# Two norms in a row folded into one scale, and eighteen DMA issues moved between queues, in a two-block transformer kernel on one core

## The chip, the core and the metric

The kernel runs on one core of a Trainium2 chip. The metric is the device time of one execution in microseconds (us), here the median of several executions. The core has a matrix engine (PE), a vector engine (DVE), a scalar engine (ACT), GpSimd (POOL) and SyncE (SP), each with an instruction queue of its own, executed in order; DMAs are issued by SP, ACT and POOL. Engines wait for each other by semaphores only.

## The reference

512 tokens of width 1024 in float32 pass through two blocks. Cut to what matters here:

```
# end of block 1
x = x + gate2 * peer(h2, ...)          # 128 tiles of 128 experts, top-16 routing in 8 heads
x = rmsnorm(x, final_g)                # norm A
# start of block 2
h = rmsnorm_2(x, ffn1_norm_2)          # norm B, on the output of norm A
x = x + 0.5 * swiglu(h, w_gate, w_up, w_down)     # FFN1
x = x + token_mixer(rmsnorm_2(x, mix_norm_2))     # attention: bias tables, lambda, "value", "qk"
x = x + 0.5 * swiglu(rmsnorm_2(x, ffn2_norm_2), ...)   # FFN2
out = rmsnorm_2(x, final_norm_2)
# rmsnorm(x, g) = x * rsqrt(mean(x*x) + 1e-6) * g
```

## The kernel before

**Layout.** `x` and all activations lie transposed: 8 tiles (`KT`) of 128 features by 512 tokens. Every product is made of three matmuls on split operands (`three`, L335 to L337: high by high, low by high, high by low). Weights come as "slabs" of 128x1024 float32 (0.5 MB) in one long `stream`: SP loads slab after slab into six `raw` slots (L1682), ACT casts it to `w_hi` (L673), and DVE, or POOL for the slabs of the queries and of the first 40 expert tiles, subtracts to get `w_lo` (L1077 on DVE, L1573 on POOL). There are three `w_hi`/`w_lo` slots, so slab k+3 can be cast only when PE is done with slab k. A call `ahead(u)` on an engine does all such work up to slab u+2.

**Order.** Each engine's program is a Python function that writes its instructions in the order in which they run; nothing else schedules. The stages in order: first block's front (to about 375 us), routing with the first expert-up tiles (375 to 650), staging of the gates (650 to 860), the tile loop over 128 expert tiles (860 to 1655), FFN1 (1659 to 2041), the projection of values, then attention (to 2330), FFN2, final norm.

**Routing stage.** Per head PE does two query slabs, five up slabs and the scores of the next head (L432). After each up slab ACT runs `gelu_out`: a gelu and one DMA issue to `gelu_scratch` (L788). After the up slabs that follow head 2, ACT also issues `bias_rows(part)` (L801), 16 times: each writes 8 maps x 16 rows x 640 floats (320 KB) of the position bias from `by_dist`, which lies in `tmp`, to DRAM. POOL's queue has the `w_lo` work of this stage and behind it the gathers of expert rows (L1626); row e+6 is gathered when DVE has used row e.

**Tile loop.** `rows_at` says which gathered rows DVE uses in which tile: the due number grows by 3.2 per tile in the first 60 tiles (the first one excepted) and by 1.1 in the others, up to 256 rows in all.

**Norms.** `square(n, k)` on ACT squares tile k of `x` for norm n, POOL adds the squares up (L1581), DVE adds the last one (`last_square`, L1097), PE sums over partitions (`norm_ones`, L370, two matmuls), ACT takes the root (`norm_root`, L700) and DVE the reciprocal (`invert`, L1092). For FFN1 the inputs are `x` times `gain_f` (the product of both gains) without the root; the scale of norm 2 (norm A) and norm 3 (norm B) comes in after the matmuls, as `rstd_2`. Norm 3 squares the x that norm 2 has already scaled (`norm_in_place`, L1410), so DVE holds back the first two pairs of FFN1's output banks until both roots are there. FFN2 has one norm there (norm 5), and its scale comes in at once.

**End of FFN1.** SP's queue has the slab loads of the value projection behind FFN1's. After the first of them it waits for the last matmul of FFN1 (`attention_place_free`), issues `mult` (L1709) and `lam_in` (L1710), and goes on with the slabs. The place of these two inputs is used by others until then. POOL waits at the same point and issues four bias loads (L1648). DVE uses `lam_in` after norm 4's last output tile.

## Time and profile before

| | |
|---|---|
| time, median of 3 runs | 2759.66 us (2754.93 to 2761.45) |
| time of the profiled execution | 2755.43 us |
| its span (first to last instruction) | 2753.5 us |
| PE busy | 2567.6 us, 93% |
| DVE, ACT, POOL busy | 1861.8, 978.4, 603.9 us |
| mean granted clock of PE | 0.976 of full speed |

A busy PE is no proof of a PE at its peak: the ends of matmuls are modelled, and at the lower clock they take longer. Where PE is idle, the row that follows the gap names what ended it, as `[8.19 <-DVE w_lo L1077]`: 8.19 us idle, ended by DVE's instruction at line 1077.

### The profile page before, as it was taken

What the parts mean: (1) busy time and instruction counts of PE and PEld (TensorE: products, weight loads), DVE (VectorE), ACT (ScalarE), POOL (GpSimd) and SP (SyncE); (2) the same over time, 40 slices, a digit from 0 to 9 for tenths busy, and PEclk for the clock granted to TensorE, in tenths of its full rate; (3) what the DMA queues carried; (4) which work ended last, traced back from release to release, by engine and by line L of the source; (5) the groups of instructions that cost most, each with busy time, mean ns of one, the idle gap of its engine ahead of it and who ended that gap; (6) DMA issues with size and microseconds to landing.
All of it is one profiled execution on the core that took longest, in us unless ns stands there. A gap on an engine that the chain in (4) does not pass through costs nothing.

```text
span 2753.5 us, 31780 instructions
## 1 busy us (share of the span) xinstructions
PE 2567.6 (93%) x12199; PEld 2156.4 (78%) x12199; DVE 1861.8 (68%) x3383; ACT 978.4 (36%) x1324; POOL 603.9 (22%) x418
## 2 busy tenths in 40 slices
PE   3996989989999999999999997999979978999997
PEld 2884779989998888888888885888857644788886
DVE  6797579878995888888888877444234646544433
ACT  2322233225774333333333334323224533423321
POOL 2400235443001545455533202000010001100000
PEclk9998999999999999999999998999989988999999
DMA  6443434666667999999999971322222210222321
GB/s 245 161 155 97 130 95 142 148 170 213 231 228 247 333 347 340 342 346 339 365 382 362 373 245 54 104 96 94 98 90 96 85 42 16 94 97 94 99 98 46
DMA packets 190375, 505.33 MB, mean 184 GB/s; under 512 B 16465, under 2 KB 83793, under 8 KB 188561
## 3 DMA queue, kind: packets, MB, share of 16 engines
q1 hardware_dynamic: 127296, 304.85, 33.2%
q0 software_dynamic: 38144, 138.43, 13.5%
q10 hardware_dynamic: 24784, 60.03, 6.9%
q8 instruction: 97, 1.59, 0.3%
q14 instruction: 54, 0.43, 0.1%
HBM read 457.37 MB, written 45.88 MB: 183 GB/s over the span
## 4 chain that ended last, share of the span: by engine, by line
PE 82%; DVE 9%; ACT 2%; issue 2%; ACTq 2%; POOL 1%; DMA 1%; DVEq 0%; SPq 0%; POOLq 0%
PE bank L335 25%; PE bank L337 25%; PE bank L336 25%; PE bank L495 3%; DVE conv L1151 3%; ACTq L801 1%; PE bank L592 1%; DVE w_lo L1077 1%; DVE ada_acc L1065 1%; PE bank L616 1%; POOL sq_sum L1581 1%; ACT w_hi L673 1%; PE bank L432 1%; PE bank L600 1%; DMA x<-x_dram 0%
## 5 line engine op out<-in xcount | busy, mean ns | idle before, releaser
L335 PE MATMUL bank<-h_hi,w_hi 128*128 128x512 f32 (+1 forms) x2336 | 879.2, 376 | 50.2 <-DVE h_lo L1119 14.8
L337 PE MATMUL bank<-h_hi,w_lo 128*128 128x512 f32 (+1 forms) x2336 | 860.7, 368 | 0.0
L336 PE MATMUL bank<-h_lo,w_hi 128*128 128x512 f32 (+1 forms) x2336 | 860.1, 368 | 0.0
L1077 DVE TENSOR_TENSOR w_lo<-raw,w_hi 128x1024 fp32r<-128x1024 f32 x423 | 524.7, 1243 | 479.6 <-ACT w_hi L673 475.8
L673 ACT CAST w_hi<-raw 128x1024 fp32r<-128x1024 f32 x480 | 502.4, 1049 | 669.1 <-PE bank L337 571.9
L335 PEld LDWEIGHTS bank<-h_hi,w_hi 128*128 128x128 f32 x2336 | 443.5, 190 | 116.3 <-issue 40.5
L336 PEld LDWEIGHTS bank<-h_lo,w_hi 128*128 128x128 f32 x2336 | 443.6, 190 | 54.6 <-issue 2.0
L337 PEld LDWEIGHTS bank<-h_hi,w_lo 128*128 128x128 f32 x2336 | 442.4, 189 | 53.6
L335 PE MATMUL bank<-w_hi,act_hi 128*128 128x512 f32 x768 | 304.5, 397 | 6.8 <-DVE act_lo L1347 6.2
L337 PE MATMUL bank<-w_hi,act_lo 128*128 128x512 f32 x768 | 299.9, 391 | 0.0
L336 PE MATMUL bank<-w_lo,act_hi 128*128 128x512 f32 x768 | 299.8, 390 | 0.0
L1626 POOL DMA_INDIRECT rows<-expert_u_rows_dram,row_idx x128 | 169.2, 1322 | 397.9 <-DVE dots L1357 328.6
L1581 POOL TENSOR_TENSOR sq_sum<-sq_sum,spare 128x512 f32<-128x512 f32 x43 | 61.3, 1426 | 848.7 <-ACT spare L683 847.1
L1626 POOL DMA_INDIRECT rows<-expert_v_dram,row_idx x128 | 162.0, 1266 | 221.9 <-DVE y_tok L1369 150.6
L335 PEld LDWEIGHTS bank<-w_hi,act_hi 128*128 128x128 f32 x768 | 144.5, 188 | 51.8 <-issue 23.5
L1573 POOL TENSOR_TENSOR w_lo<-raw,w_hi 128x1024 fp32r<-128x1024 f32 x57 | 144.2, 2535 | 154.9 <-ACT w_hi L673 154.8
L337 PEld LDWEIGHTS bank<-w_hi,act_lo 128*128 128x128 f32 x768 | 144.5, 188 | 30.8
L336 PEld LDWEIGHTS bank<-w_lo,act_hi 128*128 128x128 f32 x768 | 144.7, 188 | 28.3
L1369 DVE SCALAR_TENSOR_TENSOR y_tok<-rows,dots,y_tok 128x1024 f32<-128x1024 f32 x127 | 162.3, 1278 | 0.2
L1357 DVE CUSTOM_DVE_ANT_0 rows<-rows,h_tok 128x1024 f32<-128x1024 f32 x128 | 155.7, 1217 | 0.0
L335 PE MATMUL bank<-f_hi,w_hi 128*128 128x512 f32 x352 | 136.9, 389 | 0.0
L336 PE MATMUL bank<-f_lo,w_hi 128*128 128x512 f32 x352 | 136.9, 389 | 0.0
(225 smaller groups left out, 2762.4 us busy)
## 6 DMA issues: line engine op xcount, KB each, us to landing
raw<-expert_u_dram SPq DMA_DIRECT2D x128, 512.0 KB, 5.5
raw<-expert_v_dram SPq DMA_DIRECT2D x128, 512.0 KB, 7.3
raw<-ffn_gate_up_dram SPq DMA_DIRECT2D x88, 512.0 KB, 3.3
raw<-w_in_dram SPq DMA_DIRECT2D x52, 512.0 KB, 4.2
raw<-ada_w_dram SPq DMA_DIRECT2D x48, 512.0 KB, 4.5
g_scratch<-stage ACTq DMA_DIRECT2D x12, 2048.0 KB, 7.7
g_tile<-g_scratch SPq DMA_DIRECT2D x32, 768.0 KB, 11.7
raw<-ffn_down_dram SPq DMA_DIRECT2D x44, 512.0 KB, 3.3
```

The costliest lines, as they stand in the source:

```text
L335: te.matmul(out, a_hi, b_hi, start=start, stop=False)
L336: te.matmul(out, a_hi, b_lo, start=False, stop=False)
L337: te.matmul(out, a_lo, b_hi, start=False, stop=stop).then_inc(sm["blocks"], 1)
L495: a = te.matmul(bank[:, j * P:(j + 1) * P], hot2[:, r, j, :], hot1[:, r, j, :], start=True, stop=True)
L673: se.copy(w_hi[:, k % SPLIT_SLOTS, :], raw[:, i % RAW_SLOTS, :]).then_inc(sm["w_hi"], 1)
L1077: ve.tensor_tensor(w_lo[:, k % SPLIT_SLOTS, :], raw[:, i % RAW_SLOTS, :], w_hi[:, k % SPLIT_SLOTS, :].bitcast(F32), ALU.subtract).then_inc ...
L1151: ve.scalar_tensor_tensor(acc, src, tap, acc, ALU.mult, ALU.add).then_inc(sm[f"tap{c}"], 1)
L1357: ve.tensor_tensor_reduce(out=s, in0=s, in1=h_tok[:], scale=1.0, scalar=0.0, op0=ALU.mult, op1=ALU.add, accum_out=dots[:, n:n + 1]).then_i ...
L1369: ve.scalar_tensor_tensor(y_tok[:], s, dots[:, n:n + 1], y_tok[:], ALU.mult, ALU.add).then_inc(sm["row_used"], 1)
L1573: ge.tensor_tensor(w_lo[:, k % SPLIT_SLOTS, :], raw[:, raw_of[k] % RAW_SLOTS, :], w_hi[:, k % SPLIT_SLOTS, :].bitcast(F32), ALU.subtract). ...
L1581: ge.tensor_tensor(sq_sum[:], sq_sum[:], sq[:, k % 2, :], ALU.add).then_inc(sm["square_add"], 1)
L1626: ge.indirect_dma_start(rows[:, e % ROWS, :], None, rows_expert[kind], bass.IndirectOffsetOnAxis(row_idx[:, n:n + 1], 0)).then_inc(sm[f"ro ...
```

## The change

It has six parts. **(a)** Norms A and B become one scale for FFN1's inputs. With r the root mean square factor of norm A, the product of both factors is 1/sqrt(mean(x^2 (g^2 + eps)) + eps^2), so ACT squares `x` times sqrt(g^2 + eps) (`both_g`), and one root with bias eps^2 gives the scale. `x` itself still needs norm A's own factor before the residual is added: its squares, root and scaling (norm 3 now) are spread over the pairs 1 to 10 of FFN1. **(b)** The 16 bias writes go from ACT's queue to POOL's, behind its last `w_lo` and ahead of the first gather. **(c)** `mult` and `lam_in` go from SP's queue to POOL's, around its four bias loads. **(d)** The due numbers of rows per tile are 3.0 and 1.2. **(e)** The table of the square root is loaded ahead of the wait in `norm_root` and at the convolution's norm. **(f)** DVE waits for `cols` explicitly at the start.

```diff
+    both_g, eps_2 = gain1, gain2[:, 0:1]
@@ tensor_program, swiglu @@
-                if n == 2 and f == 0:
+                if n == 5 and f == 0:
                     norm_ones(3)
@@ scalar_program @@
-        def square(n, k):
+        def square(n, k, scale=1.0):
-        def norm_root(n, out):
+        def norm_root(n, out, bias=eps):
+            se.preload_act_table(ACT.Sqrt)
             ac.wait_ge(sm["norm_sum"], n + 1)
-            se.activation(out[:], banks_of["norm", n][:], ACT.Sqrt, scale=1.0 / D, bias=eps[:]).then_inc(sm["norm_root"], 1)
+            se.activation(out[:], banks_of["norm", n][:], ACT.Sqrt, scale=1.0 / D, bias=bias[:, 0:1]).then_inc(sm["norm_root"], 1)
...
-                part = b - 1 - UP_PER_HEAD * (BIAS_HEAD + 1)
-                if 0 <= part < 2 * BIAS_PARTS:
-                    bias_rows(part)
...
+        ac.wait_ge(sm["both_g"], 2)
+        se.activation(both_g[:], both_g[:], ACT.Sqrt, bias=eps[:]).then_inc(sm["both_g"], 1)
         for tt in range(DT):
...
-            square(2, dt)
+            square(2, dt, both_g[:, dt:dt + 1])
...
         def swiglu(f):
-                if f == 0 and n == 0:
-                    norm_root(2, rstd)
-                    for k in range(KT):
-                        ac.wait_ge(sm["x_norm"], k + 1)
-                        square(3, k)
-                if f == 0 and n == 2:
+                if n == 0:
+                    norm_root(2 if f == 0 else 5, rstd, eps_2 if f == 0 else eps)
+                if f == 0 and 1 <= n <= 4:
+                    square(3, 2 * n - 2)
+                    square(3, 2 * n - 1)
+                if f == 0 and n == 6:
                     norm_root(3, rstd_2)
...
@@ vector_program @@
+        ve.tensor_tensor(both_g[:], col("final_g", 0, KT), col("final_g", 0, KT), ALU.mult).then_inc(sm["both_g"], 1)
+        ve.memset(eps_2, EPS * EPS).then_inc(sm["both_g"], 1)
...
-                if f == 0 and n == 0:
-                    invert(2, rstd)
-                    v.wait_ge(sm["norm_inv"], 3)
-                    norm_in_place("final_g")
+                if n == 0:
+                    invert(2 if f == 0 else 5, rstd)
+                    v.wait_ge(sm["norm_inv"], 3 if f == 0 else 6)
+                both(n)
+                if f == 0 and n == 4:
                     last_square(3)
-                if f == 0 and n == 2:
+                if f == 0 and n == 6:
                     invert(3, rstd_2)
                     v.wait_ge(sm["norm_inv"], 4)
-                    ve.tensor_tensor(rstd_2[:], rstd_2[:], rstd[:], ALU.mult).then_inc(sm["inv_2"], 1)
+                if f == 0 and 7 <= n < 7 + KT // 2:
+                    for k in (2 * (n - 7), 2 * (n - 7) + 1):
+                        ve.scalar_tensor_tensor(x[:, k, :], x[:, k, :], col("final_g", k), rstd_2[:], ALU.mult, ALU.mult).then_inc(sm["x_norm"], 1)
...
@@ pool_program @@
+        po.wait_ge(sm["bias_row"], 4)
+        for part in range(2 * BIAS_PARTS):
+            kind, q = divmod(part, BIAS_PARTS)
+            some = slice(q * P // BIAS_PARTS, (q + 1) * P // BIAS_PARTS)
+            ge.dma_start(b_dram[some, kind * 8:kind * 8 + 8, :].rearrange("q m x -> m q x"),
...
         for e in range(2 * SLOTS):
             gather(e)
...
         attention_place_free(po)
+        ge.dma_start(lam_in, t["lam_in"]).then_inc(sm["att_in"], 16)
         for m in range(4):
             load_bias(m)
+        ge.dma_start(mult[:], t["mult"]).then_inc(sm["att_in"], 16)
@@ sync_program @@
-            if key == "value" and stream[i - 1][1] != "value":
-                attention_place_free(sp)
-                nc.sync.dma_start(mult[:], t["mult"]).then_inc(sm["att_in"], 16)
-                nc.sync.dma_start(lam_in, t["lam_in"]).then_inc(sm["att_in"], 16)
...
-        due += 3.2 if tile_order[i] >= KEPT_BACK and i >= 1 else 1.1
+        due += 3.0 if tile_order[i] >= KEPT_BACK and i >= 1 else 1.2
```

**The routing stage.** These are ACT's rows of the kernel before around the first two bias writes (head 3); the names are those of the program, with the semaphores that a row waits for in brackets.

```order
L673 CAST w_hi<-raw 128x1024 [waits raw_in5]
L785 ACTIVATE gelu<-bank 128x384 [waits blocks,gelu_kept3]
L788 DMA gelu_scratch<-gelu 128x384 [waits gelu]
L801 DMA bias_scratch<-tmp 8x16x640 [waits bias_row]
L673 CAST w_hi<-raw 128x1024 [waits raw_in0]
L785 ACTIVATE gelu<-bank 128x384 [waits blocks,gelu_kept0]
L788 DMA gelu_scratch<-gelu 128x384 [waits gelu]
L801 DMA bias_scratch<-tmp 8x16x640
```

In the changed kernel they stand in POOL's queue, behind the last of its 57 `w_lo` and ahead of the gathers, whose later rows wait for DVE (`row_used`):

```order
L1559 TENSOR_TENSOR w_lo<-raw,w_hi 128x1024 [waits w_hi] x57
L1627 DMA bias_scratch<-tmp 8x16x640 [waits bias_row]
L1627 DMA bias_scratch<-tmp 8x16x640 x15
L1612 DMA rows<-expert_u_rows_dram,row_idx 128x1024 [waits route]
L1612 DMA rows<-expert_u_rows_dram,row_idx 128x1024 x5
L1612 DMA rows<-expert_u_rows_dram,row_idx 128x1024 [waits row_used] x10
```

ACT's row behind a gelu's DMA is now the next slab's cast; the first six gathers stand sixteen issues later.

**The start of FFN1.** DVE's rows of the kernel before, from the slabs 2 and 3 of FFN1 to the first output of `tmp` (`spare` is `rstd_2`):

```order
L1077 TENSOR_TENSOR w_lo<-raw,w_hi 128x1024 [waits w_hi] x2
L1092 RECIPROCAL rstd<-rstd 128x512 [waits norm_root]
L1410 SCALAR_TENSOR_TENSOR x<-x,cols,rstd 128x512 [waits norm_inv]
L1410 SCALAR_TENSOR_TENSOR x<-x,cols,rstd 128x512 x7
L1097 TENSOR_TENSOR sq_sum<-sq_sum,spare 128x512 [waits square_add,square]
L1077 TENSOR_TENSOR w_lo<-raw,w_hi 128x1024 [waits w_hi] x4
L1092 RECIPROCAL spare<-spare 128x512 [waits norm_root]
L1441 TENSOR_TENSOR spare<-spare,rstd 128x512 [waits norm_inv]
L1420 TENSOR_TENSOR tmp<-bank,spare 128x512 [waits blocks,inv_2]
```

The same place in the changed kernel:

```order
L1064 TENSOR_TENSOR w_lo<-raw,w_hi 128x1024 [waits w_hi] x2
L1079 RECIPROCAL rstd<-rstd 128x512 [waits norm_root]
L1411 TENSOR_TENSOR tmp<-bank,rstd 128x512 [waits blocks,norm_inv]
L1413 TENSOR_TENSOR tmp<-bank,rstd 128x512 [waits blocks]
L1416 TENSOR_TENSOR tmp<-tmp 128x512 [waits ffn_u,ffn_silu]
L1418 TENSOR_TENSOR f_lo<-tmp,f_hi 128x512 [waits f_hi]
L1064 TENSOR_TENSOR w_lo<-raw,w_hi 128x1024 [waits w_hi] x2
```

Between the slab pairs (2, 3) and (4, 5) there were a reciprocal, eight scalings of `x` and an addition that waits for eight squares; now there are a reciprocal and the four rows of the first pair.

**The end of FFN1.** SP's rows before:

```order
L1682 DMA raw<-ffn_gate_up_dram 128x1024 [waits w_lo_dve] x44
L1682 DMA raw<-ffn_down_dram 128x1024 [waits w_lo_dve] x22
L1682 DMA raw<-w_in_dram 128x1024 [waits w_lo_dve]
L1709 DMA mult<-mult_dram 128x512 [waits blocks]
L1710 DMA spare<-lam_in_dram 128x256
L1682 DMA raw<-w_in_dram 128x1024 [waits w_lo_dve] x23
```

And POOL's rows now, where `lam_in` and `mult` stand around the four bias loads (SP's 24 loads of `w_in_dram` follow each other):

```order
L1567 TENSOR_TENSOR sq_sum<-sq_sum,spare 128x512 [waits square_add,square] x18
L1645 DMA spare<-lam_in_dram 128x256 [waits blocks,bias_out]
L1641 DMA bias<-bias_scratch 128x512 x4
L1648 DMA mult<-mult_dram 128x512
L1651 TENSOR_TENSOR h_lo<-tmp,h_hi 128x512 [waits h_hi] x2
```

The wait for FFN1's last matmul now stands in POOL's queue alone, ahead of six issues instead of four and of two `h_lo` tiles.

## Rows read from the trace of the kernel before

**Rows 1.** The page: busy time, share of the span, instructions

```profile
PE 2567.6 (93%) x12199; PEld 2156.4 (78%) x12199; DVE 1861.8 (68%) x3383; ACT 978.4 (36%) x1324; POOL 603.9 (22%) x418
```

**Rows 2.** Windows: stretch, PE, PEld, DVE, ACT, POOL busy, PE clock, DMA share, GB/s

```profile
1680.00:1720.00 40.00, 25.55 (x92) 19.77 (x91) 23.88 (x23) 12.98 (x18) 9.14 (x6) 0.79 0.16 53
2040.00:2065.00 25.00, 6.34 (x15) 3.60 (x15) 11.31 (x11) 6.12 (x8) 3.87 (x5) 0.59 0.56 205
```

**Rows 3.** Chain, routing: start, duration, what (L432: a head's scores)

```profile
426.89 1.78 PE bank L432 x16
460.43 1.78 PE bank L432 x16
496.41 1.78 PE bank L432 x16
...
608.54 1.78 PE bank L432 x16
```

**Rows 4.** Bias scratch: its DMA issues, duration ns min/median/max

```profile
L801 ACTq DMA_DIRECT2D bias_scratch<-tmp x16: 577/3852/4572, 497.4 to 609.5; - x16
L1648 POOL DMA_DIRECT2D bias<-bias_scratch x16: 536/558/668, 2041.7 to 2259.9; - x16
```

**Rows 5.** Timeline, POOL, end of routing and first gathers

```profile
654.78 0.94 POOL L1626 DMA_INDIRECT rows<-expert_u_rows_dram,row_idx  x1 [0.30 <-issue]
870.19 1.01 POOL L1626 DMA_INDIRECT rows<-expert_u_rows_dram,row_idx  x1 [214.47 <-DVE dots L1357]
```

**Rows 6.** Timeline, PE and then DVE, start of FFN1

```profile
1691.97 0.76 PE L335 MATMUL bank<-h_hi,w_hi 128*128 128x512 f32 x1 [8.19 <-DVE w_lo L1077]
...
1712.31 0.76 PE L335 MATMUL bank<-h_hi,w_hi 128*128 128x512 f32 x1 [6.26 <-DVE tmp L1420]
...
1677.89 9.48 DVE L1410 SCALAR_TENSOR_TENSOR x<-x,cols,rstd 128x512 f32<-128x512 f32 x8
...
1706.80 3.35 DVE L1092 RECIPROCAL spare<-spare 128x512 f32<-128x512 f32 x1 [4.66 <-ACT spare L700]
```

**Rows 7.** Chain, FFN1: the first matmul at the recovered clock

```profile
1696.53 0.23 PE bank L336
```

**Rows 8.** Timeline, ACT in FFN1, then ACT and DVE in FFN2

```profile
1671.42 1.05 ACT L673 CAST w_hi<-raw 128x1024 fp32r<-128x1024 f32 x1 [1.30 <-PE bank L337]
...
2387.40 1.05 ACT L673 CAST w_hi<-raw 128x1024 fp32r<-128x1024 f32 x1 [7.97 <-PE bank L337]
...
2397.59 2.36 DVE L1077 TENSOR_TENSOR w_lo<-raw,w_hi 128x1024 fp32r<-128x1024 f32 x2 [0.26 <-ACT w_hi L673]
```

**Rows 9.** Waits, SP's queue, 1990 to 2110: us, times, longest

```profile
SPq L1709 <- PE bank L337: 39.6, 1, 39.6
```

**Rows 10.** Chain from FFN1's last matmul to the value projection

```profile
2040.88 0.24 PE bank L337
...
2041.99 6.91 DMA raw<-w_in_dram
...
2059.54 1.41 DVE tmp L1106 x2
...
2061.82 0.76 PE bank L335
```

**Rows 11.** Chain, the same norm behind FFN2's last matmul

```profile
2736.82 0.24 PE bank L337
...
2744.55 0.75 DVE x L1410
```

**Rows 12.** Windows of the tile loop, columns as in rows 2

```profile
1170.00:1270.00 100.00, 99.86 (x492) 87.78 (x492) 84.09 (x107) 34.57 (x49) 54.40 (x39) 1.00 0.97 343
1500.00:1550.00 50.00, 50.00 (x222) 41.38 (x222) 43.01 (x53) 19.85 (x26) 16.39 (x15) 1.00 1.01 361
```

**Rows 13.** Timeline, ACT: first norm's table load, then end of tile loop

```profile
35.53 1.28 ACT L700 ACT_TABLE_LOAD   x1 [5.96 <-PE bank L370]
...
1654.37 0.59 ACT L906 COPY y_all<-bank 128x512 f32<-128x512 f32 x1 [0.77 <-PE bank L337]
```

More of the change, by code:

```diff
@@ L118, in program @@
     semaphores("c_sig c_act ada_step ada_sum mod gains")
-    semaphores("square square_add square_last norm_sum norm_root norm_inv scaled h_hi h_lo h_lo_pool")
+    semaphores("square square_add square_last norm_sum norm_root norm_inv scaled h_hi h_lo h_lo_pool both_g")
     semaphores("pads p_out window mixed a_out sig_out glu tap0 tap1 tap2 tap3 conv_sum centered conv_sq conv_sqsum conv_root "
@@ L750, in scalar_program @@
             se.copy(b_hi[:, c, :], tmp[:, c, :]).then_inc(sm["b_hi"], 1)
+        se.preload_act_table(ACT.Sqrt)
         ac.wait_ge(sm["conv_sqsum"], CT)
@@ L795, in q_out @@
             se.copy(q_t[:, n // 2 % 2, n % 2, :], banks_of["query", n][:]).then_inc(sm["q_out"], 1)
-        def bias_rows(part):
-            kind, q = divmod(part, BIAS_PARTS)
-            some = slice(q * P // BIAS_PARTS, (q + 1) * P // BIAS_PARTS)
-            ac.wait_ge(sm["bias_row"], 4)
-            se.dma_start(b_dram[some, kind * 8:kind * 8 + 8, :].rearrange("q m x -> m q x"),
-                         by_dist[:, kind * BIAS_L:(kind + 1) * BIAS_L].unsqueeze(1).to_broadcast([DIL_HEADS, P // BIAS_PARTS, BIAS_L])).then_inc(
-                             sm["bias_out"], 16)
         ac.wait_ge(sm["const_in"], 80)
@@ L917, in swiglu @@
                 ahead(slab_of[f"gate_up{f}", 2 * n + 1])
-                if f == 0 and n == 0:
-                    norm_root(2, rstd)
-                    for k in range(KT):
-                        ac.wait_ge(sm["x_norm"], k + 1)
-                        square(3, k)
-                if f == 0 and n == 2:
-                    norm_root(3, rstd_2)
-                if f == 1 and n == 0:
-                    norm_root(5, rstd)
-                waiting.append(n)
-                if f == 0 and n < 2:
-                    continue
-                for m in waiting:
-                    event = FT * f + m + 1
-                    ac.wait_ge(sm["ffn_g"], event)
-                    se.activation(tmp[:, m % 2 * 2, :], tmp[:, m % 2 * 2, :], ACT.Silu).then_inc(sm["ffn_silu"], 1)
-                    if m == 0:
-                        ffn_place_free(ac, f)
-                    ac.wait_ge(sm["ffn_m"], event)
-                    se.copy(f_hi[:, m, :], tmp[:, m % 2 * 2, :]).then_inc(sm["f_hi"], 1)
-                waiting.clear()
+                if n == 0:
[4 more added lines that the diff above has]
+                if f == 0 and n == 6:
+                    norm_root(3, rstd_2)
+                event = FT * f + n + 1
+                ac.wait_ge(sm["ffn_g"], event)
+                se.activation(tmp[:, n % 2 * 2, :], tmp[:, n % 2 * 2, :], ACT.Silu).then_inc(sm["ffn_silu"], 1)
+                if n == 0:
+                    ffn_place_free(ac, f)
+                ac.wait_ge(sm["ffn_m"], event)
+                se.copy(f_hi[:, n, :], tmp[:, n % 2 * 2, :]).then_inc(sm["f_hi"], 1)
             k = slab_of[f"ffn_down{f}", 0]
@@ L1120, in normed @@
                                             ALU.subtract).then_inc(sm["h_lo"], 1)
+        v.wait_ge(sm["cols_in"], 16)
         v.wait_ge(sm["c_sig"], 1)
```

25 lines of the change are left out of this document (10 added, 15 removed).

## The prediction

> **What bounds the kernel now.** I began with the page: PE is busy for 2567.6 of 2753.5 us [rows 1], so at most some 186 us are to be had from its gaps, and a change pays where PE waits or where its clock is low. Then I went through windows of the span and, where PE was not full, through the chain, the waits and each engine's timeline. Three places touch the change. At FFN1's start PE works 25.6 of 40 us at a mean clock of 0.79, and around FFN1's end 6.3 of 25 at 0.59 [rows 2]. In the routing stage the scores of successive heads stand 33.54 us apart as long as ACT writes no bias rows (426.89 to 460.43), but three heads later it is 608.54 - 496.41 = 112.13 us for three [rows 3]. Elsewhere, in the tile loop above all, PE is full (99.86 of 100 us, 50.00 of 50) [rows 12].
>
> **Part b, bias writes.** A write holds ACT's queue for 3.85 us in the median, 16 times [rows 4]. Behind it stand the next slab's cast, on which POOL's `w_lo` and then PE wait, and the next gelu. A head of 33.54 us holds two query slabs of 24 matmuls at 0.23 [rows 7], 1.8 us of scores [rows 3] and five up slabs, which leaves some 4.2 us for one of these; ACT with cast (1.05 [rows 8]), gelu, its DMA and a write is slower than that. The three heads with 15 of the writes take 112.13 - 3 x 33.54 = **11.5 us** more than undisturbed ones. The writes gone, ACT does there what it does for the heads before, and 33.54 us per head should come back. That is my value; the lower bound is half of it, if something else paces these heads too (DVE's routing is the candidate), the upper 12, with the last write.
>
> On POOL the writes cost their issues. The trace has no such write from POOL. The nearest rows are POOL's own bias loads, 0.56 us each [rows 4], also 128 runs to or from DRAM, and a gather's issue, 0.94 us [rows 5]; the farthest is ACT's 3.85 us. I take 1, near the gather: 16 us, at most 62. Behind them stand six gathers, last issued at 654.78; the next one, which waits for DVE's first row, comes at 870.19 after 214 us of rest [rows 5]. Even 62 us are covered; with 7 us for a landing (a slab's, [rows 10]) the cover ends at about 207 / 16 = 13 us an issue. Cost 0. The first reader of the written rows comes at 2041.7 [rows 4].
>
> The Trainium skill speaks against this move: its page "SBUF — State Buffer", section "SBUF: two separate sides", says that while DVE runs an operation that holds both port pairs, GpSimd can't write the descriptors of its DMAs, and the transfer starves. In the tile loop, with DVE 84% busy [rows 12], gathers are issued in time, so what the rule does under a fuller DVE no row here shows. By the rule the writes would be spread over the staging stage; what that would cost is the rival "starved" below.
>
> **Part a, FFN1's start.** PE waits 8.19 us for `w_lo` of slab 4, because DVE first scales eight tiles (9.48 us) and then waits for eight squares, and 6.26 us for the first bank, because two norms must be through [rows 6]. After each gap the matmuls go at the lower of the clock's two levels: from 1691.97 to 1696.53, 4.56 us, ten are issued [rows 6, 7], which at full clock take ten times 0.23; that is 2.3 us lost, and the same after the second gap. Sum: 8.19 + 6.26 + 2 x 2.3 = **19.0 us**.
>
> What is late next? The new order is FFN2's: one root, one reciprocal, the first pair's four DVE rows, then `w_lo` of slabs 4 and 5. In FFN2 it is 2397.59 + 1.2 (half of the two's 2.36), less 2387.40, so 11.4 us from the cast of slab 3 to `w_lo` of slab 4 [rows 8]. FFN1's cast is at 1671.42, so `w_lo` 4 is there at 1682.8, and PE stopped for it at 1691.97 - 8.19 = 1683.8 [rows 6]. One microsecond to spare, so the first gap closes wholly. The second doesn't arise, since the banks go free with the first pair. Norm 3's leftovers (eight squares, one more root with its two table loads of 1.28 [rows 13], a reciprocal of 3.35, eight scalings that took 9.48 together [rows 6]) lie over ten pairs of 48 matmuls, some 11 us each, of which ACT's two casts take 2.1 and DVE's two subtractions 2.4 [rows 8]: cost 0, up to 3 if a cast slips behind the root. In return ACT now takes a root of `both_g` right before it copies out the last tiles' sums: a table load of 1.28 and an operation on eight columns, estimated at 0.2 from that load and the copies of 0.59. ACT idled 0.77 before the last of these copies [rows 13], so 1.5 - 0.77 = **0.7 us** is lost, 1.5 if that idle doesn't help.
>
> **Part c, FFN1's end.** SP's wait of 39.6 us [rows 9] holds back the second value slab until PE ends at 2041.12; it lands 6.91 us after 2041.99, ACT casts, DVE subtracts, and only then does DVE, in its queue's order, add the last output tile to `x`, from which the norm follows; PE starts at 2061.82, after 20.7 us [rows 10]. Behind FFN2's last matmul the same norm has no such slab in front: from 2737.06 (2736.82 + 0.24) to the first use of the reciprocal at 2744.55, 7.5 us [rows 11]. From that use to PE's first value matmul it is 2061.82 - 2059.54 = 2.3 us [rows 10]. So 9.8 us in place of 20.7: **10.9 us** gained. The restart at the low clock stays, as PE has still rested. `mult` and `lam_in` are needed after norm 4's eight tiles, ten or more microseconds after PE's start; POOL issues six DMAs at 0.56 [rows 4], done at 2045, ahead of its first `h_lo`: cost 0, and up to 3 if `mult` lands late, since DVE's later `w_lo` stand behind that wait.
>
> **Part e.** Only where the table load waited is something to be had: at norm 0 it stands at 35.53 behind PE [rows 13], on the chain to the first matmul: **1.3 us**. At the other roots the load had no wait before either. The Trainium skill, page "ScalarE: Activation LUTs", section "What ACT_TABLE_LOAD costs", adds a drain of 1.38 us to a load of 1.28; by it the term would be 2.7. The row shows 1.28 for the load itself, and I go by the row.
>
> **Part d.** The first phase gets lighter for DVE (0.2 rows less per tile) where PE was full anyway: gain 0 to 2. The second phase gets 0.1 row more per tile. Its DMA engines show a share of 1.01 at 361 GB/s [rows 12]; a tile of 18 matmuls, 4.1 us, then moves 51 KB more, 12.5 GB/s. Loads come in time there today, with six slots each, so I take 0; if 361 were a ceiling, the 68 tiles would take 3.5% longer, 0.14 us each, 9.8 us. Part f costs nothing: `cols` is there before the signal that DVE waits for.
>
> **Sum.** 11.5 + 19.0 - 0.7 + 10.9 + 1.3 = 42.0 us off the span of 2753.5, so 2711.5; the profiled execution's own time was 2755.43, which gives 2713.4. It was 4.2 under the median of the three runs, whose spread is 6.5 us; against the median it is 2717.7. I say **2715**.
>
> **The rivals.**
> - *Forecast, all three gaps close:* 2715, own range 2708 to 2722. Chance 0.66.
> - *Something next in line.* Half the bias term (DVE's routing), or `w_lo` 4 late by more than its one microsecond: the gap then opens and brings the low clock, 2 + 2.3 us; or `mult` late. For it: the margin in FFN1 is one microsecond. Against: FFN2 runs that very order without a wait. 4 to 10 us given back, 2719 to 2725, chance 0.18.
> - *The tile loop turns to its DMAs* (part d): +10, 2725. For it: the share of 1.01. Against: no cast in that phase waits for a load. Chance 0.07.
> - *Part c isn't worth it:* value slabs were late, but the slabs behind them or `mult` on POOL's slower queue come late instead, so only the slab's own landing is saved, 6.9: 2719. Chance 0.04, within the second's range.
> - *Starved, and slower than before.* POOL's 16 writes get no turn while DVE is full in the staging stage, and are issued at its end, 860 us, at ACT's pace of 3.85 [rows 4]: 62 us, six gathers of 0.94 [rows 5] and 7 us of landing, so the first row is there at 935 in place of 869, and PE, whose `act_lo` stands behind that row in DVE's queue, waits 66 us. 2715 + 66 = 2781. Spread evenly instead, it costs nothing until an issue takes 13 us, and the sign turns at 13 + 42 / 16 = 15.6. For it: no row shows POOL issuing under a full DVE. Against: DVE is left free between its instructions, and the first writes fall before staging begins. Chance 0.03. (The Trainium skill's rule above is this mechanism.)
> - *More than counted:* DVE's relief in phase one and the deeper prefetch help elsewhere, 3 to 8 more, 2708. Chance 0.02.
>
> The first, the second and the fourth hold 0.88 and lie within 2708 to 2725; with the DMA case's edge I give 2706 to 2728. A measurement of this kernel tells 0.2%, 5.5 us, from nothing. Slower is the starved case alone, 0.03; within 0.2% would take a second mishap on top of one of these, 0.02; faster 0.95.
>
> **What the profile of the changed kernel would show.** Right, if the scores of heads 4 to 7 stand 33.5 us apart; if PE's rows at FFN1's start show no wait above 1 us after the first pair, with a clock of 1.0 there; if PE rests 9.8 us behind FFN1 and the chain there has no DMA; if the first norm's table load stands before PE's sum ends. POOL's writes should take about 1 us each and end by 670, the first rows be used at 865 or so. Wrong, if PE waits for DVE's rows at 870, if casts in tiles 60 to 127 wait for loads, or if slab 4 or the root of norm 3 shows up among PE's waits.

## The result: 0.3% slower, and the profile after

The changed kernel takes 2767.88 us (median of 6 runs, 2764.74 to 2772.9), the kernel before 2760.55 us in the same session (6 runs, 2754.93 to 2763.53). The ratio is 1.0031, with a 95% interval of 1.0019 to 1.0042. The prediction was 2715: wrong in sign, and 53 us off. The profiled execution took 2764.74 us, its span is 2762.9.

First the page, the row that answers to [rows 1]:

```profile
span 2762.9 us, 31782 instructions
PE 2570.1 (93%) x12199; PEld 2163.2 (78%) x12199; DVE 1865.6 (68%) x3384; ACT 982.0 (36%) x1328; POOL 608.7 (22%) x436
```

PE works 2.5 us more than before, in a span 9.4 longer: the loss is idle time. Windows show where (stretch, PE, PEld, DVE, ACT, POOL busy, PE's clock, DMA share, GB/s):

```profile
500.00:610.00 110.00, 110.00 (x608) 104.28 (x607) 105.69 (x375) 35.48 (x46) 57.28 (x24) 1.00 0.44 139
650.00:860.00 210.00, 166.96 (x1157) 165.73 (x1156) 160.21 (x437) 115.57 (x123) 6.37 (x4) 0.89 0.84 211
1696.00:1736.00 40.00, 39.48 (x171) 30.46 (x170) 30.64 (x34) 25.31 (x35) 12.66 (x9) 1.00 0.23 79
2058.00:2083.00 25.00, 16.32 (x60) 12.36 (x59) 18.57 (x24) 10.94 (x15) 6.61 (x8) 0.80 0.23 79
```

The routing stage is full, FFN1's start is full (39.48 of 40 where [rows 2] had 25.6), and FFN1's end works 16.3 of 25 us in place of 6.3. In the staging stage PE rests 43 us of 210. In the kernel before it rested 4 in the same stretch:

```profile
650.00:860.00 210.00, 205.68 (x1450) 205.18 (x1449) 192.09 (x513) 147.16 (x159) 4.50 (x5) 0.98 0.62 227
```

Cut at the same events, the two traces add up:

| stretch | before, us | after, us | difference |
|---|---|---|---|
| start to the scores at 376 | 376.43 | 376.12 | -0.3 |
| to the last scores in [rows 3] | 232.11 | 220.60 | -11.5 |
| to DVE's first used row | 261.30 | 310.89 | **+49.6** |
| tile loop, to FFN1's first matmul | 789.16 | 789.95 | +0.8 |
| FFN1, to its last matmul's end | 382.1 | 363.0 | -19.1 |
| to the first value matmul | 20.7 | 9.8 | -10.9 |
| the rest | 691.7 | 692.5 | +0.8 |

The sum is +9.4. The three large gains of the forecast are there, and one stretch takes them all back. The heads' scores (chain, as in [rows 3]) stand 33.54 us apart to the end:

```profile
496.10 1.78 PE bank L433 x16
529.64 1.78 PE bank L433 x16
563.18 1.78 PE bank L433 x16
596.72 1.78 PE bank L433 x16
```

Behind FFN1 (chain, answers to [rows 10]) no transfer is left between the last matmul and the norm:

```profile
2060.36 0.24 PE bank L338
2060.62 0.70 DVE x L1440
...
2062.85 1.11 PE bank L371 x2
...
2064.70 3.36 DVE rstd L1079
...
2070.36 0.77 PE bank L336
```

Now the staging stage. The chain there:

```profile
661.67 1.13 ACT stage L845
662.82 45.89 DMA g_scratch<-stage
708.79 1.02 ACT stage L845
...
721.76 5.63 ACTq L791
727.39 20.43 another core or an unknown queue
747.90 1.02 ACT stage L845
```

The first 2 MB chunk needs 45.89 us to land; ACT can't refill that half of its buffer until it has, and PE waits for ACT. It happens twice, for 43.3 us in all. The first line is from ACT's waits of 650 to 860 us (us in total, times, longest); the others are from the DMA view of the kernel before, 630 to 720 us (KB each, median us from issue to landing), where a chunk took 7.2:

```profile
ACT stage L845 <- DMA g_scratch<-stage: 43.3, 2, 26.2
```

```profile
raw<-expert_u_dram SPq DMA_DIRECT2D x14, 512.0 KB, 3.8
g_scratch<-stage ACTq DMA_DIRECT2D x3, 2048.0 KB, 7.2
gelu_scratch<-gelu ACTq DMA_DIRECT2D x13, 192.0 KB, 3.5
rows<-expert_u_rows_dram,row_idx POOLq DMA_INDIRECT x6, 6.2
```

POOL's timeline (answers to [rows 5]) shows no trouble in issuing:

```profile
636.23 9.71 POOL L1627 DMA_DIRECT2D bias_scratch<-tmp  x16
646.24 1.05 POOL L1612 DMA_INDIRECT rows<-expert_u_rows_dram,row_idx  x1 [0.30 <-issue]
```

Sixteen writes in 9.71 us, 0.6 us each, which is better than forecast. But see how they land. The first two lines are the tile's own (answers to [rows 4]); the second of them counts the 16 later bias loads in, so the third gives the writes alone (DMA view, 630 to 720 us), 60.9 us in the median:

```profile
L1627 POOL DMA_DIRECT2D bias_scratch<-tmp x16: 596/596/828, 636.2 to 645.3; - x16
...
DMA to landing us min/median/max: 2.8/9.4/119.2
```

```profile
bias_scratch<-tmp POOLq DMA_DIRECT2D x16, 320.0 KB, 60.9
```

And here is the DMA view of ten microseconds in the middle of it, 647 to 657 us (packets, MB, share of the 16 engines; then the issues of the stretch with the median us to landing):

```profile
DMA packets 261, 0.52 MB, mean 52 GB/s; under 512 B 160, under 2 KB 160, under 8 KB 261
q0 software_dynamic: 261, 0.52, 97.6%
raw<-expert_u_dram SPq DMA_DIRECT2D x2, 512.0 KB, 39.6
gelu_scratch<-gelu ACTq DMA_DIRECT2D x1, 192.0 KB, 33.5
rows<-expert_u_rows_dram,row_idx POOLq DMA_INDIRECT x6, 127.4
```

All 16 engines are busy 97.6% of the time with POOL's queue alone, and they move 52 GB/s, a seventh of the 361 that [rows 12] show at the same share. Of the 261 packets 160 are under 512 B; the other 101 carry the 0.52 MB, some 5 KB each, in up to 0.976 x 160 / 101 = 1.5 us. (The 0.58 and 0.29 us a packet in the expectations below are means over all packets, small ones too.) Everyone else waits meanwhile: two slabs land after 39.6 us, the gelu row after 33.5, six gathers after 127.

### The profile page after: what moved, and what is told of

Same layout as the page of the kernel before. It is cut to its first block, busy times and chain, and to the rows that moved or that the text cites. A ratio compares the mean times of both kernels' runs of the same rounds, so it can differ in the third digit from the quotient of the medians.

```text
span 2762.9 us, 31782 instructions
## 1 busy us (share of the span) xinstructions
PE 2570.1 (93%) x12199; PEld 2163.2 (78%) x12199; DVE 1865.6 (68%) x3384; ACT 982.0 (36%) x1328; POOL 608.7 (22%) x436
## 4 chain that ended last, share of the span: by engine, by line
PE 84%; DVE 8%; DMA 2%; ACT 2%; issue 1%; another core or an unknown queue 1%; POOL 1%; ACTq 0%; DVEq 0%; POOLq 0%
PE bank L336 26%; PE bank L337 26%; PE bank L338 26%; PE bank L496 3%; DVE conv L1139 3%; DMA g_scratch<-stage 2%; PE bank L593 1%; DVE w_lo L1064 1%; PE bank L617 1%; DVE ada_acc L1052 1%; PE bank L601 1%; ACT w_hi L674 1%; PE bank L433 1%; DMA x<-x_dram 1%
## 5 line engine op out<-in xcount | busy, mean ns | idle before, releaser
L1357 DVE SCALAR_TENSOR_TENSOR y_tok<-rows,dots,y_tok 128x1024 f32<-128x1024 f32 x127 | 162.6, 1280 | 0.2
L496 PE MATMUL bank<-hot 128*128 128x128 f32 x768 | 106.6, 284 | 45.6 <-ACT stage L845 35.2
L496 PEld LDWEIGHTS bank<-hot 128*128 128x128 f32 x768 | 103.4, 199 | 47.0 <-ACT stage L845 35.8
```

Of the source, the lines that this page charges most:

```text
L496: a = te.matmul(bank[:, j * P:(j + 1) * P], hot2[:, r, j, :], hot1[:, r, j, :], start=True, stop=True)
L1357: ve.scalar_tensor_tensor(y_tok[:], s, dots[:, n:n + 1], y_tok[:], ALU.mult, ALU.add).then_inc(sm["row_used"], 1)
```

## The experiments

All times are medians of 4 to 6 runs; each batch has its own runs of the kernel before (2758.44 to 2760.70), and the ratio is to those.

**E1, the writes back on ACT.** What is left of the change without part b's move?

```diff
-        po.wait_ge(sm["bias_row"], 4)
-        for part in range(2 * BIAS_PARTS):
-            ... ge.dma_start(b_dram[some, ...], ...)
+                if 0 <= part < 2 * BIAS_PARTS:     # in act_program, per up slab from head 3 on
+                    bias_rows(part)
```

> The changed kernel with the 16 bias writes put back into ScalarE's queue, where the kernel before has them; everything else of the change stays. Crowding theory (all 16 writes in flight at once, from POOL's software queue, slow every other transfer of the staging stage, and cost some 50 us there): the staging loss is gone and the 11.5 us of term b are given back, so about 2717.7 + 11.5 = 2729 us, 31 faster than before; ratio near 0.989. Rival (the staging stage lost its time to another part of the change: the new row rates, or the table loads): still 2775 or more, since term b is given back as well. The first rows of the tile loop would be used near 868 us by the first, near 915 by the second.

2731.86 us, ratio 0.9898 (0.9883 to 0.9913). The first row is used at 872 us. The staging loss belongs to the writes.

**E2, part b alone in the kernel before.** The reverse.

```diff
-                    bias_rows(part)                # ACT
+        for part in range(2 * BIAS_PARTS): ... ge.dma_start(...)   # POOL, ahead of the gathers
```

> The kernel before with part b alone: the 16 bias writes go from ScalarE's queue to POOL's, behind its last w_lo and ahead of the six gathers. Crowding theory: it gains 11.8 us in the routing stage and loses about 50 in the staging stage, so 2760.5 + 38 = 2798 us, ratio near 1.014. Rival (another part makes the staging stage slow): 2749, 11.8 faster than before.

2796.80 us, ratio 1.0140 (1.0124 to 1.0155). Both directions agree: part b alone costs 37 us net and is the whole of the loss.

**E3, POOL's writes spread.** One behind each of POOL's steps from head 3 on.

```diff
                 ahead(slab_of["up", b])
                 b += 1
+                part = b - 1 - UP_PER_HEAD * (BIAS_HEAD + 1)
+                if 0 <= part < 2 * BIAS_PARTS:
+                    bias_rows(part)                # ge.dma_start
```

> The changed kernel with the same 16 writes in POOL's queue, but one after each of POOL's steps from the first up slab of head 3 on (where ScalarE issued them before), so that they are in flight one or two at a time and not 16 at once. If it is the burst that hurts: routing keeps 33.5 us per head, staging is as before, 2718 us, and a transfer of bias rows lands in about 10 us. Rival (each transfer that POOL issues from these eight partitions is slow by itself, 0.58 us a packet against 0.14 in ScalarE's queue): the 2048 packets take 16 engines 74 us of the 110 us in which they are written, slab loads come late there, and the loss only moves into the routing stage: 2740 or more, with waits of ScalarE's casts for slab loads between 500 and 610 us.

2732.70 us, ratio 0.9897 (0.9882 to 0.9912). Staging is clean, but the routing stage is as slow as before or slower (three heads in 117.0 us, 112.1 before). The loss has moved, as the rival said, but the rival's number was 2740 or more and its path another: no cast of ACT waits for a slab load there. The timeline holds the surprise. ACT issues no bias write here, only its gelu rows, which take 0.33 us elsewhere:

```profile
543.47 0.33 ACTq L791 DMA_DIRECT2D gelu_scratch<-gelu  x1
...
547.63 4.31 ACTq L791 DMA_DIRECT2D gelu_scratch<-gelu  x1
...
553.45 6.12 ACTq L791 DMA_DIRECT2D gelu_scratch<-gelu  x1
```

So the 3.85 us of [rows 4] are not the price of an issue on ACT: its gelu issues are held too while POOL's writes crawl. POOL's own issues of the writes are not (0.61 us in the median).

**E4, half and half.** Eight writes spread, eight in the burst.

```diff
-                if 0 <= part < 2 * BIAS_PARTS:
+                if 0 <= part < BIAS_PARTS:
+        for part in range(BIAS_PARTS, 2 * BIAS_PARTS):   # behind the routing work
+            bias_rows(part)
```

> The changed kernel with 8 of the 16 writes spread as in the kernel before this one in the list, and 8 left at the end of POOL's routing work. A dose: by the burst theory half the writes cost about half of the 50 us in the staging stage, so about 2718 + 25 = 2743 us (a queue that only has a limit of outstanding transfers near 16 would give less than half, 2720). If the writes are harmless and something else slows the staging stage: 2768, as with all 16.

2740.56 us, ratio 0.9939 (0.9925 to 0.9952), some 24 us over a kernel without the loss. The number fits the expected 2743, but partly by luck: in the trace the routing stage loses 6.6 us to the eight spread writes (three heads in 107.2 us, 100.6 in the change), and the staging stage some 17 to the other eight, from the last scores to the first used row, where 25 were expected and all 16 cost 50. In these two traces the loss of the staging stage grows faster than the number of writes in the burst.

**E5, E6, E8, 128 source partitions.** All writes so far read `by_dist` on partitions 0 to 7, each row 16 times. Here the small matmul gets the table's columns 16 times, so that its result stands on all 128 partitions, and a write reads one row from each. E5 issues from ACT (as E1), E6 in a burst from POOL (as the change), E8 spread from POOL (as E3).

```diff
-    by_dist = tmp[0:DIL_HEADS].rearrange("p a s -> p (a s)")
+    by_dist = tmp[:].rearrange("p a s -> p (a s)")
-   te.matmul(bank[0:DIL_HEADS, 0:width], table[:, kind * 8:kind * 8 + 8], buckets[...])
+   te.matmul(bank[:, 0:width], table[:, kind], buckets[...])      # 128 columns
-   ge.dma_start(b_dram[some, ...].rearrange("q m x -> m q x"), by_dist[...].unsqueeze(1).to_broadcast([8, 16, BIAS_L]))
+   ge.dma_start(b_dram[some, ...], by_dist[...])
```

> As the first experiment (writes in ScalarE's queue, one per step from head 3 on), but the bias rows are built on all 128 partitions: the small matmul's stationary operand holds the table's eight columns 16 times, and each write reads 128 partitions, one row from each, where all others read eight partitions, each row 16 times. Same 2048 packets of 2560 B to the same places. Source theory (a packet is slow, 0.29 us in ScalarE's queue and up to 0.58 in POOL's, because 16 engines read few partitions at once): packets near 0.14, ScalarE's issues of writes near 0.4 us and not 3.8, routing at 33.5 us a head, so 2732 - 11.5 = 2720 us. Rival (the rows' destination or the number of transfers makes them slow): as with eight partitions, 2732.

> The changed kernel, all 16 writes in a burst on POOL's queue at the end of its routing work, but read from 128 partitions. Source theory: the 5.2 MB are through in some 20 to 25 us, the first chunk of the staging stage lands a few microseconds late, 2718 to 2728 us. Rival (POOL's software queue itself is slow, or lets its packets crowd out the others, whatever they read): staging loses its 50 us again, 2768.

> POOL's queue, spread over heads 3 to 6, from 128 partitions. Source theory: no stall in the routing stage and none in staging: 2717 to 2720 us, the best of these kernels, with all three terms of the forecast. Rival (software queue slow by itself): as the spread kernel that reads eight partitions, 2732.

E5: 2719.16 us, ratio 0.9848 (0.9835 to 0.9860). E6: 2716.59, 0.9841 (0.9828 to 0.9854). E8: 2716.62, 0.9840 (0.9828 to 0.9853). The queue and the moment no longer matter (the three lie within 3 us), and E6, the change as it was but for its source, lies where the forecast put it. ACT's issue of a bias write, in the same place in its queue as in [rows 4], falls from 3.85 us to 0.53:

```profile
L804 ACTq DMA_DIRECT2D bias_scratch<-tmp x16: 525/526/1485, 498.3 to 598.9; - x16
```

**E7, the eight-partition writes on SP's queue, spread.**

```diff
             load(i)
+            if i in write_after:                   # one behind each of 16 slab loads, heads 3 to 6
+                bias_rows(write_after[i])          # nc.sync.dma_start
```

> The changed kernel with the writes from eight partitions in SyncE's queue, each behind a slab load of heads 3 to 6. SyncE waits for nothing that others need at once, so a theory by which only the issuing queue is held up gives 33.5 us a head: 2718 us. Rival (the 16 DMA engines are what is slow, so whoever issues next, ScalarE's gelu rows above all, is held up): routing loses 8 to 15 us, about 2730, with ScalarE's gelu issues of 4 us and more though it issues no bias write; or more, if slab loads queue behind the writes.

2718.47 us, ratio 0.9848 (0.9835 to 0.9861): the first theory's number. The transfers are still slow, but only SP's issues are held (3.64 us in the median), and SP runs some slabs ahead:

```profile
L1683 SPq DMA_DIRECT2D bias_scratch<-tmp x16: 340/3637/4925, 486.2 to 598.1; - x16
```

The rival, that the engines hold up every queue, fails for the issues: ACT's gelu issues took 0.33 us here. It holds for the landings, which cost no time here: from 480 to 630 us slabs landed after 10.8 us and gelu rows after 9.5, where the change without writes in that stretch has 3.6 and 3.8.

**E9, 128 source partitions, old order of destinations.** E6 also changed how the destination is walked (runs of 20 KB instead of 2560 B, and 1280 packets instead of some 2300). E9 keeps the old walk.

```diff
-   ge.dma_start(b_dram[some, ...], by_dist[...])
+   ge.dma_start(b_dram[some, ...].rearrange("q m x -> m q x"), by_dist[...])     # source row 16 m + q
```

> The wide burst on POOL's queue (bias rows on 128 partitions), but each write fills the destination in the old order (map outermost, then the 16 rows of 2560 B that lie 40 KB apart), so the packets are cut as with eight partitions (about 2304 packets for the 16 writes) and only the source differs: row 16 m + q of the source comes from partition 16 m + q and not from partition m. The table comes laid out 16 times instead of being copied so by its load. Source theory: packets of about 0.1 to 0.2 us, 2717 to 2722 us. Rival (the destination's short runs are slow, and the wide kernels were fast since their rows lie in runs of 20 KB): packets of 0.5 us, 50 us lost in staging, 2768.

2721.29 us, ratio 0.9860 (0.9843 to 0.9876). Against E6 that is 0.0019 or 5 us more, give or take 6, so at most a small part of the 50 us hangs on the destination; the source is the cause.

**E10, a burst on SP's queue**, at 636 us, from eight partitions.

```diff
+            if i == raw_of[slab_of["up", UP_PER_HEAD * HEADS + 1]] + RAW_SLOTS:
+                for part in range(2 * BIAS_PARTS):
+                    bias_rows(part)                # nc.sync.dma_start
```

> The changed kernel with the 16 writes from eight partitions in a burst on SyncE's queue, at the time POOL's burst has in the changed kernel (636 us). If the eight source partitions alone set the loss: 16 writes crowd out the chunk, the gelu rows and the gathers as before, 2765. If it takes POOL's queue to hold 16 writes in flight at once (SyncE's issues took 3.6 us each where they followed slabs, so few are in flight, at 0.25 us a packet): the others pass between them, staging loses 0 to 15 us, 2718 to 2733.

2791.61 us, ratio 1.0121 (1.0104 to 1.0138): worse than either expectation. The chunk did land sooner (24.3 us in the median from 630 to 720 us, 45.9 in the changed kernel). What I had left out is the queue itself: SP needed 94 us to issue the 16 writes, the next slab loads stand behind them, and a cast waited for one. From the waits of 630 to 800 us, and from windows (columns as above) in the middle of that wait:

```profile
ACT w_hi L674 <- DMA raw<-expert_u_dram: 70.8, 1, 70.8
```

```profile
707.00:717.00 10.00, 0.00 (x0) 0.00 (x0) 0.00 (x0) 0.00 (x0) 0.00 (x0) 0.50 0.47 50
```

No engine of the core works, SP's queue has nearly all of the traffic (0.49 of 0.50 MB), and the writes still move 50 GB/s. So the limit has nothing to do with other traffic of this core, nor with POOL's queue. The share is 0.47 here, half of POOL's 0.98. The Trainium skill, page "DMA: Bandwidth & Descriptors", section "Why a DMA increments its semaphore by 16 and not by 1", says that a transfer uses as many engines, up to 16, as divide the outermost sizes of both sides; these are 8, and 0.47 of 16 engines agrees. A burst of the same writes from POOL's queue fills all 16 (0.98) for the same 50 GB/s; why the two queues differ, no run here shows.

**E11, old row rates** (in E6), and **E12, `mult` and `lam_in` on SP again** (in E6): the forecast's terms d and c by themselves.

```diff
-        due += 3.0 if tile_order[i] >= KEPT_BACK and i >= 1 else 1.2      # E11
+        due += 3.2 if tile_order[i] >= KEPT_BACK and i >= 1 else 1.1
```

```diff
+            if key == "value" and stream[i - 1][1] != "value":            # E12, and not on POOL
+                attention_place_free(sp)
+                nc.sync.dma_start(mult[:], ...); nc.sync.dma_start(lam_in, ...)
```

> The wide burst kernel (2716.6) with part d taken back: 3.2 and 1.1 rows per tile again. The forecast gave part d nothing: 2716 to 2718, no difference. Rivals: the new rates cost time in the second phase of the tile loop, up to 9.8 us, so 2707; or they help in the first, so 2719.

> The wide burst kernel (2716.6) with mult and lam_in loaded by SyncE again, between the first and the second value slab. By the forecast's term c SyncE's wait for their places alone makes the second value slab late, and the gap behind FFN1 grows from 9.8 to 20.7 us: 2727. Rival (the shorter norm chain of the new order, not the slab, made most of that gap shorter): under 5 us, 2717 to 2721.

E11: 2717.76 us, ratio 0.9852 (0.9835 to 0.9868), 3 us from E6, give or take 6: part d is worth nothing that can be told. E12: 2725.26, 0.9877 (0.9860 to 0.9893), that is 0.0036 x 2760 = 9.9 us slower than E6, also give or take 6. In its chain the value slab's transfer of 6.97 us and the late root are back, and PE's value matmul starts 20.8 us after FFN1's end (2023.67 - 12.31 to 2032.13), as in [rows 10]. Here the chain, then PE's timeline:

```profile
2012.24 6.97 DMA raw<-w_in_dram
```

```profile
2023.67 2.05 PE L371 MATMUL bank<-sq_sum,ones 128*128 128x512 f32 x2 [12.31 <-DVE sq_sum L1084]
2032.13 0.77 PE L336 MATMUL bank<-w_hi,h_hi 128*128 128x512 f32 x1 [6.42 <-DVE h_lo L1104]
```

**E13 to E18, what of the source is slow.** All six are the changed kernel's burst on POOL with the old walk of the destination; only the partitions that hold the bias rows differ (and, for that, the width of the small matmul and of its table, which comes laid out for it). The diff of E14 (others in the table):

```diff
-    by_dist = tmp[0:DIL_HEADS].rearrange("p a s -> p (a s)")
+    by_dist = tmp[0:4 * DIL_HEADS].rearrange("p a s -> p (a s)")      # map m on partitions 4 m to 4 m + 3
-   by_dist[...].unsqueeze(1).to_broadcast([DIL_HEADS, 16, BIAS_L])
+   by_dist[...].unsqueeze(1).to_broadcast([4 * DIL_HEADS, 4, BIAS_L])
```

```diff
+   tmp[0:P:16]...                                          # source in E15;  tmp[0:32:4] in E16
+   by_dist[part % 2 * 32:part % 2 * 32 + DIL_HEADS, ...]   # source in E17;  part % 2 * 8 in E18
```

> The changed kernel's burst on POOL's queue with the old order of destinations, but the bias rows on 16 adjacent partitions (each map twice), so that a partition is read for 8 consecutive rows and not for 16. A dose: if a source partition, or a port that neighbours share, is what is slow, twice the partitions give packets of 0.58 / 2 = 0.29 us and a burst of some 55 us instead of 110, so 2725 to 2740 us. If only the broadcast (any row read more than once in a write) is slow: 2765.

> The same with 32 adjacent partitions, each read for 4 consecutive rows. Dose theory: packets of 0.15 to 0.2 us, 2718 to 2725 us. Broadcast theory: 2765.

> The same with 8 source partitions again, each read for 16 rows in a row, but 16 partitions apart (0, 16, ... 112) instead of adjacent. If neighbours share the way out and distance helps: about 2720 us. If it is the one partition that 16 engines read at the same time, which distance doesn't change: as the changed kernel, 2765.

> The burst of the changed kernel from eight source partitions that stand four apart (0, 4, ... 28), each read for 16 rows in a row. Between 647 and 657 us the burst kernels so far moved 52 GB/s from eight adjacent partitions, 104 from 16, 201 from 32, but 107 from eight that are 16 apart. Theory A (four neighbours share one way out of about 26 GB/s, and some ways repeat over the 128 partitions): these eight use as many ways as all of 0 to 31, so about 200 GB/s and 2717 us, no slower than with 32. Theory B (what counts is how many partitions are read, and a distance above a few partitions helps by a factor of two): as the eight that are 16 apart, 107 GB/s and 2729 us. The Trainium skill, page SBUF — State Buffer, section on Door 1, the DMA port swizzle, states theory A: sixteen ports, of which bits 2 to 4 and bit 6 of the partition number choose one.

> The burst from 16 partitions, of which each write reads eight adjacent ones: the even writes 0 to 7, the odd ones 32 to 39. Theory A with the ways repeating every 32 partitions (0 and 32 share one; 0, 16, ... 112 then use four, which is what their 107 GB/s say): only two ways are used, 52 GB/s, and the time is that of the changed kernel, 2768. Theory B (number of partitions and distance count): at least as fast as 16 adjacent ones if writes overlap, 2728 or so; and if they don't overlap at all, 2768 as well, which the next run tells apart. The Trainium skill, same page and section, says that bit 5 doesn't change the port.

> As the run before this one, but the odd writes read partitions 8 to 15 and not 32 to 39; everything else is the same. Theory A: four ways are used, and as far as writes of both kinds are in flight together, the rate rises above 52 GB/s: between 2728 (104 GB/s, full overlap) and 2768 (none). Theory B: the same time as the run before.

| kernel | source partitions | time, us | ratio, interval | GB/s, 647 to 657 us | GB/s, 647 to 652 us |
|---|---|---|---|---|---|
| the change | 0-7 | 2767.88 | 1.0031 (1.0019 to 1.0042) | 52 | 50 |
| E17 | 0-7 and 32-39 in turn | 2771.38 | 1.0048 (1.0032 to 1.0065) | 52 | 54 |
| E13 | 0-15 | 2727.93 | 0.9887 (0.9870 to 0.9903) | 104 | 107 |
| E15 | 0, 16, ... 112 | 2729.31 | 0.9896 (0.9878 to 0.9913) | 107 | 105 |
| E18 | 0-7 and 8-15 in turn | 2723.67 | 0.9869 (0.9854 to 0.9883) | 98 | 99 |
| E14 | 0-31 | 2716.58 | 0.9854 (0.9837 to 0.9870) | 201 | 193 |
| E16 | 0, 4, ... 28 | 2719.37 | 0.9857 (0.9842 to 0.9871) | 226 | 205 |
| E9 | 0-127 | 2721.29 | 0.9860 (0.9843 to 0.9876) | 251 | 302 |

Both columns count all queues. In the first the three fast kernels have other traffic too: of E16's 226 GB/s POOL's queue moved 171, of E14's 201 it moved 182. In the second POOL's queue has all of it, in E16 all but 0.01 MB of 1.02.

The windows of E17, of E18 and of E16, one after the other, read as those above:

```profile
647.00:657.00 10.00, 10.00 (x68) 9.95 (x68) 10.00 (x26) 5.87 (x7) 8.48 (x6) 0.92 1.01 52
```

```profile
647.00:657.00 10.00, 10.00 (x65) 10.00 (x65) 10.00 (x28) 5.77 (x7) 8.27 (x6) 0.86 0.98 98
```

```profile
647.00:657.00 10.00, 10.00 (x61) 10.00 (x60) 9.92 (x26) 5.42 (x6) 7.97 (x5) 0.82 0.98 226
```

The number of partitions doesn't explain it: eight give 52, 107 or, as the second column has it, 205 GB/s, and 16 give 54, 99 or 107. The number of times a row is read doesn't either (16 times in E15, E16 and the change). Theory A holds in all three of its tests, and E17 against E18 is the cleanest, since the two kernels differ in one constant, 32 or 8, and by 48 us (E18's 2724 lies even under the 2728 of full overlap).

By theory A four neighbours share one way out of about 26 GB/s (52 / 2), the next four have another, 0 to 7 and 32 to 39 share theirs, and 0, 16, ... 112 have four. There is a rival that no run was made for: eight neighbours share a way of 52 GB/s, and the ways repeat every 32 partitions. It gives the same numbers for every row but the last. There it allows 4 x 52 = 208 GB/s, and E9's writes moved 302 (1.51 MB in 5 us), so it fails. No run reads 0 to 3 and 4 to 7 apart.

The Trainium skill, page "SBUF — State Buffer", section on Door 1, the DMA port swizzle, says what theory A says: bits 2 to 4 and bit 6 of the partition number choose one of 16 ports, at 27.2 GB/s each. Estimates from that figure are 54 GB/s for the change and E17 (2 ports), 109 for E13, E15 and E18 (four) and 218 for E14 and E16 (eight); the second column has 50 and 54, then 107, 105 and 99, then 193 and 205, so the traces agree. For E9 (all 16) it would be 435, and 302 stay well below, at a share of 0.98. The faster rate of E9 against E14 buys no time in the kernel: 2721.29 and 2716.58 us, no difference beyond their intervals.

Several versions beat both kernels: E6, E8 and E14 at 2716.6, E5, E7 and E16 within 3 us of them.

## Why the prediction was wrong

*The step that failed* is "On POOL the writes cost their issues ... Cost 0", with "7 us for a landing", a slab's. The issue was priced well (I took 1 us, it is 0.60, done at 646 us). The transfer wasn't priced at all: 5.2 MB at 52 GB/s is 100 us of nearly all 16 engines. What stood in place of that price was the landing of a slab, 7 us; the writes landed after 60.9 us in the median. I asked who waits for the writes, and rightly found nobody before 2041 us. I didn't ask who stands beside them: chunks, gelu rows, slabs and gathers. The term was 0 and measured 49.6 us.

*That the writes were dear could be read in the trace before.* I took 3.85 us for the cost of an issue in ACT's queue and looked for what POOL's queue charges. It was the transfer: 327680 B at 52 GB/s are 6.3 us a write, near the 112.13 / 15 = 7.5 us from one write to the next in the slow heads. E3 and E5 show it, as the issue time moves to ACT's gelu rows in one and vanishes in the other. The DMA view of the kernel before, 480 to 630 us, has it without any experiment (queue, packets, MB, share of 16 engines):

```profile
q10 hardware_dynamic: 5056, 9.18, 34.0%
q1 hardware_dynamic: 4120, 15.04, 31.5%
```

ACT's queue q10, with bias and gelu rows, needs 3.7% of the engines per MB, the slabs' queue 2.1%. In the changed kernel q10, there with gelu rows alone, moves 4.67 MB at 8.6%, so 1.84% per MB. Before, 20 gelu rows (3.93 MB) would be 7.2% of q10's 34.0, and leave 26.8% for the 16 writes' 5.24 MB: 5.1% per MB. In E5 the same queue with 128 source partitions moved 9.77 MB at 18.9%. What the trace before didn't show is the price on POOL's queue. E3 has it, in the same stretch:

```profile
q0 software_dynamic: 2304, 5.25, 47.8%
```

That is 9.1% per MB from the same eight partitions, nearly twice ACT's 5.1%. The move didn't only set the writes beside the staging stage; it also had each of them hold about twice the DMA engine time.

*"Starved, and slower"* had the right sign and the wrong mechanism: no write's issue was held up, the first rows were used late since transfers crawled, and "slower" with a chance of 0.03 rested on the wrong rival. The Trainium skill's rule on descriptors (page "SBUF — State Buffer", section "SBUF: two separate sides"), which I weighed there, doesn't show in the writes: POOL issued them at 0.60 us each in the change, and at 0.53 in E8, where DVE was busy for 105.67 of the 110 us from 500 to 610. One gather behind the burst took 3.52 us to issue; why, no run shows.

*The other terms* measured (forecast in brackets): b's gain in the routing stage 11.5 (11.5); a 19.1 (19.0), with PE busy 39.48 of 40 us at FFN1's start; c 10.9 in the trace (10.9), 9.9 by E12; d nothing that can be told (0), by E11; `both_g` and the tile loop 0.8 (0.7). Term a and that of `both_g` have no run of their own; they are read from the table of stretches, and agreement to 0.1 us there is finer than two traces can vouch for. Term e (1.3) can't be seen in the time: the table load does stand before PE's sum ends (29.43 and 35.28 us), but the scores at 376 come only 0.3 us earlier, and they scatter by four microseconds between these kernels (374.8 to 378.8). With the source mended, as in E6, the whole is 0.9841, or 44 us, beside the 42.0 of the sum.

## What to carry to other kernels

A transfer off the critical path still has a price, in engine time: compare each queue's share of the DMA engines with its bytes, and suspect a queue that needs more share per MB than the slab loads. A DMA issue that takes microseconds is a symptom of slow transfers in front, and moving it to another queue moves the transfer, not the cause; here it also raised the engine time per MB, from 5.1% to 9.1%. Before a DMA reads few partitions, count the groups of four it touches, and count 0 to 7 and 32 to 39 once: spreading eight rows to every fourth partition, or four copies over 32, was worth about 50 us here. No run here writes to few partitions.

## What the runs showed that I had not expected

- Eight adjacent SBUF partitions (0 to 7) feed DMAs at 50 to 52 GB/s, with all engines of the core at rest as with all at work, from SP's or POOL's queue; partitions 0, 4, ... 28 let some 205 GB/s through, all 128 let 302 (five microseconds of E16 and of E9).
- Slow transfers keep their DMA engines: at a share of 0.98 the 16 engines moved 52 GB/s, and other transfers took 6 to 20 times as long to land (7.2 us became 45.9 for the chunks, 6.2 became 127 for the gathers). From SP's queue the same 50 GB/s held half of that, 0.47.
- Slow transfers on one queue can hold the issue on another: ACT's gelu row took 4 to 7 us to issue at some places with POOL's writes in flight, at most others 0.33. With the same writes on SP's queue it did not; why, these runs leave open.
